# Mixers' first products on x times the norm's weights, with the norm's root multiplied in behind them

**Profiler page.** The page is one execution under the profiler, slowest core; times in us unless marked ns, Lnnn a source line. Parts: engine busy times, 40 slices in busy tenths (PEclk is TensorE's granted clock), DMA queues, the critical chain, the costliest instruction groups (busy, mean ns, idle before and its releaser), DMA issues.

```text
span 2756.7 us, 52164 instructions
## 1 busy us (share of the span) xinstructions
PE 2666.6 (97%) x22237; PEld 2515.3 (91%) x22237; DVE 1528.1 (55%) x1842; ACT 1158.3 (42%) x1571; POOL 283.6 (10%) x294
## 2 busy tenths in 40 slices
PE   7999999999999999999999999999999999989998
PEld 7998987999999886699999989799999989978998
DVE  4556744655565445465465553565555558446554
ACT  4434544543444344343344333343343335435442
POOL 0000004100200125110010000010010000042000
PEclk9999999999999999999999999999999999999999
DMA  5544532554544535444455453454455455135443
GB/s 190 167 138 146 158 89 65 168 168 139 178 157 145 189 112 168 137 153 161 142 171 167 141 175 121 130 173 163 149 169 167 140 153 153 57 101 163 158 141 101
DMA packets 415628, 404.26 MB, mean 147 GB/s; under 512 B 14787, under 2 KB 411951, under 8 KB 415087
## 3 DMA queue, kind: packets, MB, share of 16 engines
q1 hardware_dynamic: 411348, 397.42, 45.5%
q0 software_dynamic: 4096, 4.20, 0.6%
HBM read 385.19 MB, written 16.39 MB: 146 GB/s over the span
## 4 chain that ended last, share of the span: by engine, by line
PE 83%; DVE 9%; ACT 4%; POOL 2%; issue 2%; DMA 1%; SPq 0%; POOLq 0%; ACTq 0%
PE psum L363 21%; PE psum L364 20%; PE psum L365 20%; DVE w_lo L345 2%; DVE x L576 1%; DVE y L574 1%; POOL fbuf L424 1%; ACT w_hi L338 1%; PE psum L2730 1%; DVE g_cacc L1624 1%; POOL fbuf L420 1%; PE psum L1164 1%; PE psum L1049 1%; PE psum L1181 1%; PE psum L2116 1%
## 5 line engine op out<-in xcount | busy, mean ns | idle before, releaser
L345 DVE TENSOR_TENSOR w_lo<-raw,w_hi 128x2048 fp32r<-128x2048 f32 (+3 forms) x366 | 747.0, 2041 | 525.3 <-ACT w_hi L338 525.2
L363 PE MATMUL psum<-xn_hi,w_hi 128*128 128x288 f32 x3248 | 970.0, 299 | 10.2 <-DVE w_lo L345 6.8
L364 PE MATMUL psum<-xn_lo,w_hi 128*128 128x288 f32 x3248 | 961.1, 296 | 0.0
L365 PE MATMUL psum<-xn_hi,w_lo 128*128 128x288 f32 x3248 | 957.9, 295 | 0.0
L338 ACT ACTIVATE w_hi<-raw 128x2048 fp32r<-128x2048 f32 (+3 forms) x366 | 623.7, 1704 | 714.4 <-PE psum L365 672.4
L363 PEld LDWEIGHTS psum<-xn_hi,w_hi 128*128 128x128 f32 x3248 | 611.6, 188 | 19.5 <-issue 8.6
L365 PEld LDWEIGHTS psum<-xn_hi,w_lo 128*128 128x128 f32 x3248 | 614.5, 189 | 0.0
L364 PEld LDWEIGHTS psum<-xn_lo,w_hi 128*128 128x128 f32 x3248 | 613.0, 189 | 0.6
L364 PE MATMUL psum<-h_lo,w_hi 128*128 128x288 f32 x1408 | 415.5, 295 | 0.0
L363 PE MATMUL psum<-h_hi,w_hi 128*128 128x288 f32 x1408 | 415.0, 295 | 0.0
L365 PE MATMUL psum<-h_hi,w_lo 128*128 128x288 f32 x1408 | 414.9, 295 | 0.0
(11 more groups left out here) (578 smaller groups left out, 3129.8 us busy)
## 6 DMA issues: line engine op xcount, KB each, us to landing
raw<-w_ffn_up SPq DMA_DIRECT2D x176, 1024.0 KB, 5.1
raw<-w_ffn_down SPq DMA_DIRECT2D x64, 768.0 KB, 4.2
raw<-w_ffn_down SPq DMA_DIRECT2D x64, 640.0 KB, 3.9
raw<-gdn_w_in SPq DMA_DIRECT2D x32, 1024.0 KB, 5.9
raw<-mlstm_w_in SPq DMA_DIRECT2D x12, 1024.0 KB, 5.4
raw<-gdn_w_out SPq DMA_DIRECT2D x8, 1024.0 KB, 6.7
raw<-cache_mla_latent SPq DMA_DIRECT2D x64, 128.0 KB, 2.2
a_split<-cache_mla_latent SPq DMA_DIRECT2D x64, 128.0 KB, 2.3
```

What stands on the lines that cost most here:

```text
L345: dve.tensor_tensor(spread(w_lo[slot(u, i)], u), packed(raw[u % NRAW], u), spread(w_hi[slot(u, i)], u).bitcast(F32), ALU.subtract).then_in ...
L363: pe.matmul(out, wh[:, k, c], hi(k), start=st, stop=False)
L364: pe.matmul(out, wh[:, k, c], lo(k), start=False, stop=False)
L365: last = pe.matmul(out, wl[:, k, c], hi(k), start=False, stop=sp_)
```

**Old kernel.**

- median of 3 runs: 2759.89 us (2758.80 to 2761.08)
- span of the profiled execution: 2756.7 us (its own device time is not listed beside it)
- TensorE (PE) busy: 2666.6 us, 97%
- VectorE (DVE) busy: 1528.1 us, 55%
- ScalarE (ACT) busy: 1158.3 us, 42%
- GpSimd (POOL) busy: 283.6 us, 10%
- granted TensorE clock: full in all 40 slices of the page
- PE matmul on the weights waited for DVE's low part: 6.8 us in 14 waits, longest 1.5 us

**Computes.**

```python
def _rmsnorm(x, g):
    y = x * lax.rsqrt(jnp.mean(x * x, axis=-1, keepdims=True) + EPS)
    return y * g

for layer in range(DEPTH):
    x = x + 0.5 * _rmsnorm(_swiglu(_rmsnorm(x, ng[0]), w_up, w_down), ng[1])
    h = _rmsnorm(x, ng[2])          # the norm that the change is about
    if kind == 0: h = _gdn_mixer(h, ...)      # h @ w_in, causal conv, silu, delta rule, @ w_out
    elif kind == 1: h = mla(h, ...)           # h @ w_in, norms of cq and ckv, attention, @ w_out
    else: h = _mlstm_mixer(h, ...)            # h @ w_in, gates, chunks, @ w_out
    x = x + _rmsnorm(h, ng[3])
    x = x + 0.5 * _rmsnorm(_swiglu(_rmsnorm(x, ng[4]), w_up, w_down), ng[5])
```

**Modification.** Every sublayer now enters as the FFNs do. Tile by tile, ScalarE makes the high part and VectorE the low part of x times the gains, right after that tile's update; TensorE multiplies the first two weight units (DeltaNet and mLSTM: 256 columns of the first products and the gates) against each tile as it comes. GpSimd adds the squares up in four operations, TensorE sums over partitions within the next unit, and ScalarE makes the root. What was multiplied without the root takes it afterwards: in DeltaNet GpSimd multiplies each of the 12 convolution buffers, the tails and z; VectorE the gates; in mLSTM VectorE multiplies q and k, ScalarE v, GpSimd most of o; in MLA the root enters the inner norms through their epsilon, and the rotary key is multiplied. The sum over squares on TensorE and its 14 unread matmuls are gone.

```diff
-                if sub[0] != "ffn":
-                    for i in range(H):
-                        pe_sum_squares(pe, 2 * n, i)
-                    pe_filled(pe, ubase[n], 2, 14)
                 PE[sub[0]](pe, n)
...
-        cuts = lambda n: KC if n < NSUB and subs[n][0] == "ffn" else H
+        cuts = lambda n: KC if n < NSUB else H
...
+        def pe_enter(pe, n, outs):
+            u0 = ubase[n]
+            pe.wait_ge(lo_ready, u0 + 1)
+            pe.wait_ge(second_lo_ready, n + 1)
+            weights = [tuple(entry_weights(n, g)) for g in range(2)]
+            for k in range(KC):
+                pe.wait_ge(xhi_ready, entered(n) + k + 1)
+                for g, out, c in outs:
+                    hi, lo = weights[g]
+                    pe.matmul(out, hi[:, k, c], xn_hi[:, k, :], start=k == 0, stop=False)
+                    pe.matmul(out, lo[:, k, c], xn_hi[:, k, :], start=False, stop=False)
+                pe.wait_ge(xlo_ready, entered(n) + k + 1)
+                for i, (g, out, c) in enumerate(outs):
+                    last = pe.matmul(out, weights[g][0][:, k, c], xn_lo[:, k, :], start=False, stop=k == KC - 1)
...
         def pe_gdn(pe, n):
+            pe_enter(pe, n, [(0, psum[:, m, 0:T], tile(m)) for m in range(2)] + [(1, psum[0:32 + HG, 4, 0:T], slice(0, 32 + HG))])
...
+                if i > 0:
+                    pe_unit(pe, u0 + 1 + i, [psum[:, 2 * (i % 2), 0:T], psum[:, 2 * (i % 2) + 1, 0:T]], xn(xn_hi), xn(xn_lo),
+                            True, True, ready=(lambda k: pe_enter_sums(pe, n) if k == 6 else None) if i == 1 else None)
...
         def pool_gdn(pool, n):
+            pool.wait_ge(r_ready, 2 * n + 1)
...
+            for i in range(12):
+                once(pool, "g_evac", i + 1)
+                v = cbuf[:, i % 2, :, 3:3 + SEQ]
+                pool.tensor_tensor(v, v, rp.to_broadcast([P, 2, SEQ]), ALU.mult)
+                v = by_token(cbuf[:, i % 2, :, 3 + SEQ:CW])[:, :, :, 3:7]
+                pool.tensor_tensor(v, v, rs.to_broadcast([P, 2, NB, NT]), ALU.mult).then_inc(sem("g_cbuf_normed"), 1)
...
         def act_gdn(act, n):
             for i in range(12):
-                act_split(act, u0 + i + 2)
-                if i < 2:
-                    act_gates(act, i)
+                if i not in (0, 2):
+                    act_split(act, u0 + i + 2)
+                if i == 1:
+                    act_root(act, 2 * n)
+                    act_gates(act, 0)
+                    act_split(act, u0 + 4)
...
         def dve_gdn(dve, n):
+            dve_split(dve, u0 + 2)
...
+            dve_split(dve, u0 + 3)
+            dve.wait_ge(unit_used, u0 + 2)
+            dve.wait_ge(r_ready, 2 * n + 1)
...
             for i in range(12):
-                if i < 11:
+                if 2 < i < 11:
                     dve_split(dve, u0 + i + 2)
                 if i == 0:
+                    dve_split(dve, u0 + 4)
                     gates(dve, step)
...
-                once(dve, "g_evac", i + 1)
+                once(dve, "g_cbuf_normed", i + 1)
...
         def pe_mla(pe, n):
+            pe_enter(pe, n, [(g, psum[:, 2 * g + m, 0:T], tile(m)) for g in range(2) for m in range(2)])
...
                     once(pe, "a_csq", 2)
...
+                    pe_enter_sums(pe, n)
...
         def pe_mlstm(pe, n):
+            pe_enter(pe, n, [(0, psum[:, m, 0:T], tile(m)) for m in range(2)] + [(1, psum[0:32 + LH, 4, 0:T], slice(0, 32 + LH))])
```

More of the change, by code:

```diff
@@ L107, in tables @@
            ("own", own.reshape(NS, NB * NS)), ("causal", np.concatenate([causal, 0 * causal, causal], axis=1)),
-           ("fold", np.tile(np.eye(NS, dtype=np.float32), (4, 1)))]
+           ("fold", np.tile(np.eye(NS, dtype=np.float32), (4, 1))),
+           ("norm", np.tile(np.array([[EPS * QR / D, EPS * KVR / D, EPS * EPS]], np.float32), (P, 1)))]
     base = [("ident", np.eye(P, dtype=np.float32)), ("turn", np.eye(P, CH, dtype=np.float32)), ("ones", np.ones((P, P), np.float32))]
@@ L282, in trunk @@
         NSUB = len(subs)
-        entries = [u for u, sub in zip(ubase, subs) if sub[0] == "ffn"]
+        entries = list(ubase)
         def slot(u, i=0):
@@ L372, in second_of @@
         def second_of(n):
-            return ubase[n] + 1 if n < NSUB and subs[n][0] == "ffn" else None
+            return ubase[n] + 1 if n < NSUB else None
         def act_second(act, n):
@@ L401, in trunk @@
         squares_before = lambda q: H * q + q // 2
[L403 to L409, removed]
         sq_sum, sum_step = sem("sq_sum"), sem("sum_step")
         sq_part, sq_total = fbuf[:, 0], fbuf[:, 1, 0, :]
-        summed = lambda q: q // 2 + 1 + sum(s_[0] == "ffn" for s_ in subs[:(q + 1) // 2])
-        steps_before = lambda q: 2 * (q // 2) + 3 * sum(s_[0] == "ffn" for s_ in subs[:(q + 1) // 2])
+        steps_before = lambda q: 5 * (q // 2) + 3 * (q % 2)
         def pool_sums(pool, q):
@@ L433, in pe_filled @@
                 pe.matmul(psum[:, bank, 0:T], buf[:, 0:P], buf[:, 256:256 + T], start=True, stop=True)
+        enter_bank = lambda n: 3 if subs[n][0] in ("ffn", "mla") else 5
         def pe_enter_sums(pe, n):
-            pe.wait_ge(sq_sum, summed(2 * n))
-            pe.matmul(psum[:, 3, 0:T], ones, sq_total, start=True, stop=True).then_inc(ss_done, 1)
+            pe.wait_ge(sq_sum, 2 * n + 1)
+            pe.matmul(psum[:, enter_bank(n), 0:T], ones, sq_total, start=True, stop=True).then_inc(ss_done, 1)
         def pe_leave_part(pe, n):
             pe.wait_ge(y_copied, H * n + 1)
-            pe.wait_ge(sq_sum, summed(2 * n + 1))
+            pe.wait_ge(sq_sum, 2 * n + 2)
             pe.matmul(psum[:, 1, 0:T], ones, sq_total, start=True, stop=False)
@@ L465, in act_square_x, with act_enter @@
             act.activation(sq[:, 2 * i:2 * i + 2, :], x[:, 2 * i:2 * i + 2, :], ACT.Square).then_inc(sq_ready, 1)
-        def act_pre(act, n):
-            if subs[n][0] in ("gdn", "mlstm"):
-                act_split(act, ubase[n] + 1)
-            for i in range(H):
[L472 to L481, removed]
+        def act_enter(act, n):
             l, g = subs[n][1], pre_gain(subs[n])
@@ L513, in dve_enter @@
                     chunk(i)
-                if i > 0 and ffn:
+                if i > 0 and n < NSUB:
                     dve_low_x(dve, n, i - 1)
[L517 to L537, removed]
@@ L539, in xn, with entry_weights @@
         def xn(part):
             return lambda k: part[:, k, :]
-        def x_chunks(pe, n):
-            return lambda k: pe.wait_ge(xlo_ready, entered(n) + k // 2 + 1) if k % 2 == 0 else None
+        def entry_weights(n, g):
+            u = ubase[n] + g
+            hi, lo = (second_hi, second_lo) if g else (w_hi[slot(u)], w_lo[slot(u)])
+            if units[u][2] > 2 * HG:
+                return wview(hi, u), wview(lo, u)
+            return (v[:, 0:KC * 64].rearrange("p (k c) -> p k c", k=KC) for v in (hi, lo))
@@ new lines, in pe_enter @@
+        def pe_enter(pe, n, outs):
[12 more added lines that the diff above has]
+                    last = pe.matmul(out, weights[g][0][:, k, c], xn_lo[:, k, :], start=False, stop=k == KC - 1)
+                    if k == KC - 1 and (i + 1 == len(outs) or outs[i + 1][0] > g):
+                        last.then_inc(unit_used, 1)
@@ L622, in pair @@
                         pe_enter_sums(pe, n)
[L624 to L642, removed]
+            pe_enter(pe, n, [(g, psum[:, 4 + 2 * g + m, 0:T], tile(m)) for g in range(2) for m in range(2)])
             pair(1, 0, 1)
@@ L873, in pool_gdn @@
             u0 = ubase[n]
+            by_token = lambda v: v.rearrange("p k (b t) -> p k b t", b=NB)
+            pool.wait_ge(r_ready, 2 * n + 1)
+            once(pool, "g_cbuf_set", 1)
+            rp, rs = rr[:, 0:1, 0:SEQ], by_token(smp(rr[:, 0:1, :]))
+            for i in range(12):
[4 more added lines that the diff above has]
+                pool.tensor_tensor(v, v, rs.to_broadcast([P, 2, NB, NT]), ALU.mult).then_inc(sem("g_cbuf_normed"), 1)
+            once(pool, "g_tail", 12)
+            v = tail[:, :, 0:3]
+            pool.tensor_tensor(v, v, rp[:, :, SEQ - 3:SEQ].to_broadcast([P, 3 * HG, 3]), ALU.mult)
+            v = by_token(tail[:, :, 3:27])
+            pool.tensor_tensor(v, v, rs[:, :, :, 1:4].to_broadcast([P, 3 * HG, NB, 3]), ALU.mult).then_inc(sem("g_tail_normed"), 1)
+            for j in range(4):
+                once(pool, "g_evac", 14 + 2 * j)
+                v = gz[:, 2 * j:2 * j + 2, :]
+                pool.tensor_tensor(v, v, rr[:, 0:1, :].to_broadcast([P, 2, T]), ALU.mult).then_inc(sem("g_z_normed"), 1)
             pool.wait_ge(unit_used, u0 + 17)
             for g in (1, 0):
-                kqm = KQM[g][slot(u0)]
+                kqm = KQM[g][slot(u0 + 16)]
                 pool.memset(kqm[:], 0.0).then_inc(sem("g_zero"), 1)
@@ L1204, in sample_old @@
                         c = 256 * t + g * P
```

(126 more changed lines are left out.)

113 lines of the change are left out of this document (52 added, 61 removed).

**After the run.** Change in run time: +0.50%.

The changed kernel took 2774.44 us (median of 4 runs, 2773.17 to 2775.39), the kernel before 2759.35 us beside it. The ratio is 1.0050, with a 95% interval of 1.0037 to 1.0063: slower by 15 us.

What follows compares the result with a forecast made beforehand. TensorE was taken to bound the kernel, idle at mixer entries: 19 us gained there against 30 us lost in DeltaNet (15 us in each of two layers), so 11 us slower, 2770 us, range 2742 to 2787 us.

Steps and rivals of the forecast that it cites:

- the late root: DeltaNet, before the convolution loop: delays gates and first convolutions, so the fifth unit's split comes late, some 4 us more.
- MLA was to gain 7 us: MLA's entry: 7 us gained, more than in the other mixers because MLA has more products to fill with.
- a wait for the sum of squares: Mixer entry: GpSimd's sum ends 23.3 us after the previous sublayer's sums; TensorE asks for it near 19 us.
- mLSTM was to gain 4 us: mLSTM's entry: an estimated 4 us gained by running most products while the tiles of x come.
- DeltaNet's entry was to gain 4 us: DeltaNet's entry: about 15 us lost before, some 4 us plus about 8 us with the change; 4 us gained.
- some 8 us were to be lost on the second unit's weights and on the sum: DeltaNet's entry: TensorE waits some 3 us for the next unit's weights, then for GpSimd's sum, about 8 us lost.
- The multiplication was to cost half of its 2 to 2.5 us in each of nine units, 11 us: DeltaNet's convolution loop, spanning two units: about half of GpSimd's multiplication, 1.2 us, lost in each of nine, 11 us.
- forecast 22 us net: Both DeltaNets: 15 us lost in each layer, 30 us, less the entry's gain of 4 us in each.
- forecast 11 us: MLA and mLSTM together: entry gains of 7 us in MLA and 4 us in mLSTM.
- The strongest case for faster: DeltaNet: multiplication hides behind splits, late root finds slack, the gain is kept: 2741 us; chance of faster 0.35.

Runs made afterwards that it cites:

- the six experiments: Six follow-up kernels, each the changed kernel with further edits in DeltaNet; in order 2757.59, 2767.58, 2790.79, 2776.11, 2758.86 and 2751.02 us.
- the short sum: Changed kernel, but in DeltaNet TensorE makes the root from the first of eight tiles, without GpSimd's sum of squares: 2758.86 us, ratio 0.9993.

**Why the prediction was right, and where its steps were off.**

The main cause: the change gives GpSimd two jobs in each DeltaNet that VectorE's convolution then waits for, the sum of squares behind the late root and the multiplication of the convolution buffers by the root. With the multiplication left out the kernel took 2757.6 us instead of 2774.4 us, and the last of the convolution's 12 weight units ended 7.0 us earlier per DeltaNet; with the root made from a single tile and no sum on GpSimd it took 2758.9 us, and that unit ended 5.3 us earlier. With both it took 2751.0 us where the kernel before, run beside it, took 2761.6 us, and 12.4 of the 13.6 us that the change had cost per DeltaNet up to that unit were back. The places of that unit come from one profiled execution of each kernel; that the two parts add up is not shown, since by the whole times each alone brings back some 16 us and both 26 us.

- Direction and size: 2770 us were forecast, 11 us slower; it was 2774.4 us, 15 us slower.
- MLA was to gain 7 us: its stretch fell by 10.5 us (237.6 to 227.2 us), and it stayed between 226.9 and 227.2 us in each of the six experiments. The forecast left room for a wait for the sum of squares. TensorE's products there lasted until the sum was ready, and no wait for it is in the trace.
- mLSTM was to gain 4 us: it gained 2.8 us in the profiled execution (187.9 to 185.1 us). The six experiments leave mLSTM as it is; two of them showed 185.1 us as well, three 187.6 to 187.7 us and one 187.9 us. In those four the clock stood at half 3.4 to 6.9 us longer in this stretch (10.2 to 13.7 us against 6.8 us). So the gain is 2.8 us in some executions and next to nothing in others.
- DeltaNet's entry was to gain 4 us: the lead was there, 4.2 us at the end of the fourth unit, and 9.0 us when GpSimd had neither job. Its parts were not as forecast: some 8 us were to be lost on the second unit's weights and on the sum, and TensorE waited 0.8 and 3.3 us for them; some 3 us more, by an estimate from that unit's 13.2 us, went to products that ran at half clock. The lead was worth nothing: with neither job the DeltaNets took 280.2 and 279.1 us, as before (278.1 and 279.3 us). VectorE has gates, convolutions and splits to do in this stretch. With neither job on GpSimd it ended the split of the fifth unit's weights 45.9 us behind the product that closes the sublayer in front, in the kernel before 46.8 us, so TensorE's early start ended in a wait of 8.8 us for that split. The prediction counted TensorE's gain at the entry without asking which engine sets the pace behind it.
- The multiplication was to cost half of its 2 to 2.5 us in each of nine units, 11 us: this step failed. The multiplication took 1.9 us a unit on average, but the loss, by the place of the twelfth unit, is 7.0 us, and it is not in the steady loop: units 8 to 11 start 7.7 us apart with and without it. There TensorE also sums squares between the units, and the multiplication takes 1.4 to 1.6 us while VectorE stands idle. The loss stands in three places: around the fifth unit (2.6 us), in front of the seventh (1.5 us) and between the eleventh and the twelfth (2.9 us, some 1.2 us of it a lower clock).
- The late root was to cost some 4 us more, at the split of the fifth unit: the place was right. TensorE waited 10.3 us there, and the unit behind the wait ran 9.0 us instead of 6.5 us, partly at half clock. The sum's and the root's part of the loss was 5.3 us, by the same place. In layer 0 the root reached VectorE 3.2 us later than with the short sum, and VectorE stood 1.0 us longer before the split of the fourth unit, most of it because the unit that stopped for the sum still held one of the two slots for split weights. VectorE's splits ran beside the sum: its three additions took 7.8 us, where at the 1.41 us of an undisturbed one they would take 4.2 us, so some 3.6 us of its lateness come from there, an estimate that no run tests.
- The two DeltaNets lost 27.6 us (13.3 and 14.3 us), forecast 22 us net; MLA and mLSTM gave 13.3 us, forecast 11 us. That the sum came out near the forecast is in part luck: within DeltaNet the multiplication was put 4 us too high and the lead at the entry 4 us too high, and these cancelled.
- The strongest case for faster was that the multiplication hides behind the splits and the root finds slack: hiding held for units 8 to 11 only, and the root found none.

**What to carry to other kernels.**

Starting TensorE earlier pays only where TensorE, or a wait that the change removes, sets the pace of the stretch that follows. In MLA that was so; in DeltaNet VectorE paced the stretch, and the lead ended in one long wait a few units later. Before a factor is moved behind the products, look at which engine takes them out and what it must do before the next weights can be ready. Work that is moved to an idle GpSimd is not free when VectorE runs beside it or waits for it.

**What the runs showed of the hardware.**

VectorE and GpSimd lengthened each other. A 128x128 cast took 1.42 us beside GpSimd's addition and 0.22 us without, a split of 128x2048 3.50 against 2.29 us, the low part of a tile 1.74 against 0.51 us: 1.2 us more each time. GpSimd's addition of 128x576 took 2.96 us behind a split that was under way and 1.41 us where VectorE's instruction was the one to wait, its multiplication of 128x512 2.78 us behind a split and 1.09 us with nothing beside it. The Trainium skill, "SBUF — State Buffer", section "SBUF: two separate sides", says that the two engines share a pair of ports as an exclusive lock: a GpSimd instruction, or a VectorE instruction in a two-port mode or with two inputs in SBUF against a GpSimd instruction that reads SBUF, has it for its whole length if it starts first, and the other is blocked. The trace agrees in this: the split that was under way when the first addition began kept its 2.29 us, the addition ended 1.3 us behind it, and the cast behind the split ended 0.1 us behind the addition. Whether the cast, which has one input, ran in a two-port mode no run here shows.

The clock of TensorE fell to half in the wait in front of the fifth unit and stayed there 5.7 us into that unit; with the wait filled by unread products the unit took 6.4 us instead of 9.0 us. The wait thus cost 2.6 us more than its length.
